# Hybrid layer: row copies of the diagonal blocks as two fp32r products, and a later place for the value transposes

### Which function is being tuned?

```python
lower = jnp.where(strict, bc[..., :, None] * kk * decay, 0.0)
eye = jnp.eye(CHUNK, dtype=jnp.float32)
rhs = jnp.concatenate([vc * bc[..., None], kc * (bc * jnp.exp(gcum))[..., None]], axis=-1)
sol = lax.linalg.triangular_solve(lower + eye, rhs, left_side=True, lower=True, unit_diagonal=True)
u, w = sol[..., :dv], sol[..., dv:]
...
for e in range(N_EXPERTS):
    hid = jax.nn.silu(t @ w_expert_gate[e]) * (t @ w_expert_up[e])
    out = out + combine[:, e:e + 1] * (hid @ w_expert_down[e])
```

### What was edited?

The blocks `own` are split into a high fp32r part (a ScalarE copy) and a low one (a VectorE subtraction), and each row copy becomes two fp32r products, with the high and with the low part, added up in the same place of the bank; `pick` is now fp32r. On TensorE the four value transposes move from ahead of `gate(1, 3)` to behind the first four pairs of rows; on VectorE the scaling of the values moves from ahead of `own_blocks(0)` to between the eighth and the ninth step of the first recursion.

```diff
+        pick = parts("pick", R_U + GRP * T, SB - 1, P)
+        R_MASK = top[0] + 6 * P
+        R_REC = R_MASK + P + NB + SB
+        own_lo, own_hi = (parts(f"own{i}", R_REC + i * HG * SB, HG * SB) for i in range(2))
...
-        pick = at(R_U + GRP * T, SB - 1, P)
...
                     b = begin(("row", grp, pr), ("rec_mul", grp * (SB - 1) + min(2 * pr + 2, SB - 1)))
-                    wait(pe, "own_ready", grp + 1)
+                    wait(pe, "own_ready", 3 * grp + 3)
                     wait(pe, "consts", 8 + CF)
                     for k in range(2 * pr, min(2 * pr + 2, SB - 1)):
-                        ins = pe.matmul(b[:, (k % 2) * HG * SB:(k % 2 + 1) * HG * SB], pick[:, k, :],
-                                        own[0].rearrange("p a s -> p (a s)"), start=True, stop=True)
+                        o = b[:, (k % 2) * HG * SB:(k % 2 + 1) * HG * SB]
+                        pe.matmul(o, pick[:, k, :], own_hi, start=True, stop=False)
+                        ins = pe.matmul(o, pick[:, k, :], own_lo, start=False, stop=True)
                     end(ins, ("row", grp, pr), "gram_mm")
...
             prep(2)
             prep(3)
+            gate(1, 3)
+            row_copies(0, range(NPR // 2))
             for p in range(NP):
                 wait(pe, "silu_ready", 2 * NP + p + 1)
                 tok_tr(vT, p, ("vtok", p), ("vtok_ready", p + 1), "vtok_tr")
-            gate(1, 3)
-            row_copies(0, range(NPR // 2))
             gate(1, 4)
             row_copies(0, range(NPR // 2, NPR))
...
+            def own_high(grp):
+
+                act.wait_ge(S["own_ready"], 3 * grp + 1)
+                act.activation(own_hi, own[0].rearrange("p a s -> p (a s)"), ACT.Copy).then_inc(S["own_ready"], 1)
...
             decay(2)
             decay(3)
+            own_high(0)
             gate_d(3)
...
             gate_d(6)
+            own_high(1)
             act.wait_ge(S["dw_done"], CF)
...
                         link(ins) if b < NB - 1 else ins.then_inc(S["own_ready"], 1)
-
-            def recursion(grp):
+                v.wait_ge(S["own_ready"], 3 * grp + 2)
+                whole = own[0].rearrange("p a s -> p (a s)")
+                TT(own_lo, whole, own_hi.bitcast(F32), ALU.subtract).then_inc(S["own_ready"], 1)
+
+            def recursion(grp, between=None):
...
                 for k in range(SB - 1):
+                    if k == SB // 2 and between is not None:
+                        between()
...
-            for p in range(NP):
-                src = ready(v, ("vtok", p))
-                tell(TT(vtok[:, :, p * P:(p + 1) * P].rearrange("p c (h d) -> p c h d", h=2),
-                        src.rearrange("p (c h d) -> p c h d", c=NT, h=2),
-                        bc(nk[:, :, 2 * p:2 * p + 2].unsqueeze(3), [P, NT, 2, DK]), ALU.mult), "vtok_ready")
+            def tokens():
+
+                for p in range(NP):
+                    src = ready(v, ("vtok", p))
+                    tell(TT(vtok[:, :, p * P:(p + 1) * P].rearrange("p c (h d) -> p c h d", h=2),
+                            src.rearrange("p (c h d) -> p c h d", c=NT, h=2),
+                            bc(nk[:, :, 2 * p:2 * p + 2].unsqueeze(3), [P, NT, 2, DK]), ALU.mult), "vtok_ready")
 
             own_blocks(0)
             dw(3)
-            recursion(0)
+            recursion(0, tokens)
```

More of the change, by code:

```diff
@@ L202, in hybrid_layer @@
         mean_w = at(take(P), P)
-        R_MASK = take(7 * P + 24)
+        assert take(7 * P + 24) == R_MASK
         pair_m = at(R_MASK, P)
@@ L206, in hybrid_layer @@
         eye_c = at(R_MASK + P + NB, SB)
-        R_REC = R_MASK + P + NB + SB
         own = [at(R_REC + i * HG * SB, HG, SB) for i in range(1)]
         inv_c = [at(R_MASK + 7 * P + 24 - HG * SB, HG, SB)]
-        assert R_REC + HG * SB <= R_MASK + 7 * P + 24 - HG * SB
+        assert R_REC + 2 * HG * SB <= R_MASK + 7 * P + 24 - HG * SB
         Sst = at(take(NP * P), NP, P)
```

### Where does the old version spend its time?

How to read it: one execution, slowest core, us unless ns; L and a number is a source line. 1 busy time by engine, 2 the same in 40 slices (tenths; PEclk the granted TensorE clock), 3 DMA queues, 4 the chain that set the end, 5 groups by cost and what they waited for, 6 DMA issues and landing times.

```text
span 881.3 us, 11391 instructions
## 1 busy us (share of the span) xinstructions
PE 788.6 (89%) x4174; PEld 605.9 (69%) x4174; DVE 558.0 (63%) x746; ACT 476.4 (54%) x665; POOL 264.3 (30%) x173
## 2 busy tenths in 40 slices
PE   3999999989897999999999936999999999999940
PEld 2688888878776988877754534677777777777720
DVE  5159879896733224443422173998898888888827
ACT  7122764734445425444311133888888888888823
POOL 2045434323321404323510002243443543442100
PEclk9899999999998969899999976999999999999985
DMA  8814320300202002045461093799999999998206
GB/s 243 289 65 152 118 94 3 132 13 27 105 13 78 20 1 96 1 165 218 149 268 68 24 354 116 265 367 369 358 379 366 363 369 342 343 358 350 81 27 271
DMA packets 50839, 163.46 MB, mean 185 GB/s; under 512 B 11320, under 2 KB 15432, under 8 KB 42350
## 3 DMA queue, kind: packets, MB, share of 16 engines
q1 hardware_dynamic: 43566, 154.47, 46.9%
q0 software_dynamic: 7232, 8.43, 2.9%
HBM read 154.48 MB, written 25.17 MB: 204 GB/s over the span
## 4 chain that ended last, share of the span: by engine, by line
PE 76%; DMA 9%; DVE 5%; ACT 3%; SPq 2%; issue 2%; POOL 1%; POOLq 0%; ACTq 0%; DVEq 0%
PE bank L396 19%; PE bank L398 18%; PE bank L397 18%; PE bank L750 6%; DMA wgu<-in_w_expert_up_dram 5%; DMA h2T_keep<-arena 3%; PE bank L795 2%; PE bank L508 1%; PE bank L669 1%; PE bank L562 1%; DVE arena L2070 1%; ACT gu_hi L1493 1%; PE bank L539 1%; PE bank L529 1%; PE bank L689 1%
## 5 line engine op out<-in xcount | busy, mean ns | idle before, releaser
L1896 DVE TENSOR_TENSOR gu_lo<-wgu,gu_hi 128x2048 fp32r<-128x2048 f32 x64 | 146.4, 2288 | 26.6 <-ACT gu_hi L1493 26.5
L1057 POOL TENSOR_TENSOR w_lo<-arena,w_hi 128x1024 fp32r<-128x1024 f32 x36 | 85.6, 2383 | 243.3 <-ACT w_hi L1188 243.3
L1493 ACT ACTIVATE gu_hi<-wgu 128x2048 fp32r<-128x2048 f32 x64 | 122.1, 1910 | 26.6 <-DMA wgu<-in_w_expert_up_dram 15.0
L396 PE MATMUL bank<-h_hi,w_hi 128*128 128x512 f32 x320 | 130.3, 407 | 0.4 <-DVE arena L1719 0.4
L397 PE MATMUL bank<-h_lo,w_hi 128*128 128x512 f32 x320 | 127.6, 399 | 0.0
L398 PE MATMUL bank<-h_hi,w_lo 128*128 128x512 f32 x320 | 127.3, 398 | 0.0
L1144 POOL DMA_INDIRECT arena<-h_rows,row_idx x32 | 77.9, 2435 | 107.4 <-DVE row_idx L1967 88.1
L396 PE MATMUL bank<-gu_hi,heT_hi 128*96 128x512 f32 x256 | 103.5, 404 | 3.5 <-DVE heT_lo L1991 2.6
L398 PE MATMUL bank<-gu_hi,heT_lo 128*96 128x512 f32 x256 | 101.7, 397 | 0.0
L397 PE MATMUL bank<-gu_lo,heT_hi 128*96 128x512 f32 x256 | 101.2, 395 | 0.0
L1150 POOL DMA_INDIRECT y_rows<-arena,row_idx x32 | 41.9, 1309 | 182.5 <-ACT arena L1532 182.5
(11 more groups left out here) (301 smaller groups left out, 1359.6 us busy)
## 6 DMA issues: line engine op xcount, KB each, us to landing
wgu<-in_w_expert_gate_dram SPq DMA_DIRECT2D x32, 1024.0 KB, 9.3
wgu<-in_w_expert_up_dram SPq DMA_DIRECT2D x32, 1024.0 KB, 19.7
wd<-in_w_expert_down_dram SPq DMA_DIRECT2D x32, 1024.0 KB, 14.6
arena<-in_w_in_dram SPq DMA_DIRECT2D x8, 2048.0 KB, 8.6
arena<-in_x_dram SPq DMA_DIRECT2D x8, 512.0 KB, 6.8
arena<-in_w_in_dram SPq DMA_DIRECT2D x4, 1024.0 KB, 10.4
y_rows<-arena SPq DMA_DIRECT2D x8, 512.0 KB, 10.7
arena<-in_w_out_dram SPq DMA_DIRECT2D x2, 2048.0 KB, 7.9
```

What stands on the lines that cost most here:

```text
L396: pe.matmul(o, wh, xh, start=first, stop=False)
L1057: gp.tensor_tensor(as_raw(w_lo[pslot(s)], s), raw(s), as_raw(w_hi[pslot(s)], s).bitcast(F32), ALU.subtract)\
L1493: act.activation(gu_hi[j % 2][:, :, ks, :], wgu[j][:, :, ks, :], ACT.Copy)\
L1896: TT(gu_lo[j][:, :, ks, :], wgu[j][:, :, ks, :], gu_hi[j % 2][:, :, ks, :].bitcast(F32), ALU.subtract)\
```

### What were the times without the change?

| | us |
|---|---|
| median of three runs (lowest to highest) | 886.28 (884.06 to 888.0) |
| profiled execution | 883.04 |
| its span in the trace | 881.3 |
| TensorE matmuls busy | 788.6 (89%) |
| VectorE busy | 558.0 (63%) |
| ScalarE busy | 476.4 (54%) |
| GpSimd busy | 264.3 (30%) |

### What did the forecast say?

TensorE and VectorE were taken to hand the chain to each other around the change. The terms +1.9 + 1.0 - 3.0 us came close to zero, so no change, 886.2 us, range 880.5 to 891.5 us.

### What happened to the run time?

Change in run time: +0.88%.

The change makes the kernel slower: 892.22 us against 884.19 us (medians of 16 runs each, lowest to highest 886.62 to 893.87 against 878.77 to 888.0). The ratio is 1.0088 with a 95% interval of 1.0067 to 1.0109, which is 7.8 us.

The account below looks back on a forecast made before the run.

Parts of the forecast that it names:

- +1.9 us in the first group of heads: First group: second half of the rows ends near 204.5 instead of 202.6 us, about 1.9 us later despite faster rows.
- the split: Behind each group's blocks: a ScalarE copy and a VectorE subtraction come in, together about 1.0 us a group.
- faster row copies: Both groups: sixty fp32 records become sixty at half the time, saving 6.4 us, 3.2 us a group; 3.0 in second-group sum.
- The bank wait: First recursion: three transposes, then the fifth gate projection, wait for banks; last release near 197 us, projection ending near 203.
- The clock: Slower side: TensorE's new idle time, some 4 us twice, lowers its clock; a gate projection costs another 5 us, 891 us; slower 0.25.

### Why was the prediction wrong?

The forecast was no change, 886.2 us, as the sum of +1.9 us in the first group of heads, +1.0 us for the split in the second and -3.0 us for its faster row copies. The kernel took 892.22 us against 884.19 us. The main cause is the new place of the value transposes: behind the first row copies, three of them and the gate projection after them take banks of PSUM that the VectorE recursion still reads, so TensorE waits step by step for the recursion. Putting only that projection ahead of the transposes, with all else of the change kept, brought the stretch up to the fifth head back from 4.69 us later than before to 1.13 us earlier, and the ratio from 1.0088 to 1.0021. The two fp32r products with the transposes left in their old place measured 1.0009, the new place with the fp32 products kept 1.0038.

No term of the sum came out. Up to the fifth head the kernel lost 4.69 us instead of 1.9 us. In the second group the split cost 2.35 us instead of 1.0 us, and the faster row copies, the term that missed most, won 0.46 us instead of 3.0 us. The step that failed in all of them is that the sum took every piece at the time it takes undisturbed: it put the fall of TensorE's clock, which the prediction itself named, and the work of GpSimd beside VectorE at nothing.

- **The bank wait: right in kind, too small in size.** The prediction named this wait and put the release of the bank near 197 us; it came at 198.20 us. The recursion began late: it stands behind the two steps of the split, and the VectorE copy that starts it took 1.69 us. That copy takes 0.28 us where GpSimd is idle, and took 0.40 us in the kernel before, where a GpSimd operation ended 0.26 us after it began. Here a GpSimd subtraction ran from 189.76 to 192.14 us and the copy ended right after it. With the transposes moved and nothing split, that GpSimd operation is over before the copy, the copy took 0.28 us, and the bank was free at 195.94 us.
- **The clock: named as the rival, and it happened.** The prediction kept it out of the sum. TensorE was idle for 3.36 us ahead of the first row copies, since the two extra steps between VectorE and ScalarE hold them back while the gate projection that used to run there now runs earlier. Then came row copies, transposes and short waits, and the granted clock was 0.67 of full speed in 190 to 200 us, where it was 1.00 before: the lower of its two levels, 1.2 against 2.4 GHz, for part of that time. The first sixteen fp32r products took 0.21 us each instead of 0.12 us at the higher level, so that the first half of the rows gained next to nothing (3.55 us against 3.69 us). The first eight products of the gate projection took 0.43 us and more instead of 0.23 us, and the whole projection 7.32 us, where the forecast had about 6 us and the kernel before 5.48 us. With the idle time filled by products that nobody reads, the clock stayed at 1.00 there and 1.55 us of the 4.69 us came back. The Trainium skill ("TensorE: Matmul & The Clock Gate", section "What's actually happening") says that the clock has two levels and follows how busy the engine has been; this trace agrees on the two levels, with products of one shape 0.23 and 0.43 us apart in the same projection.
- **The faster row copies: right at full clock, absent without it.** The prediction halved the time of a row copy. At the higher level an fp32r product of 128x256 took 0.12 us where the fp32 record took 0.216 us, so the second half of the first group gained 1.4 us (1.66 against 3.02 us). But nearly half of the sixty products ran at the lower level, with no gain over the fp32 records at the higher one. In the second group the rows were to give 3.0 us; from the first awaited row to the next gate projection 0.46 us was won (12.42 against 12.88 us), because twelve rows ran at 0.21 us and the mean's products behind them took 4.26 instead of 3.43 us.
- **The split: mis-sized in the second group.** It was put at 1.0 us. ScalarE's copy took 0.42 us, as meant, but VectorE's subtraction took 1.87 us, not 0.43 us as in the first group; the way from the start of the block sums to the ScalarE copies of the transposed blocks grew from 6.20 to 8.55 us, 2.35 us. GpSimd was in the middle of a subtraction from 232.85 to 235.19 us, and VectorE's ended at 235.47 us. The Trainium skill ("SBUF — State Buffer", section "Who interferes with whom") says that a VectorE instruction with two inputs in SBUF contends with a GpSimd instruction that reads SBUF, and that the later of the two waits until the first is done. The traces agree: 1.87 to 1.96 us in the four kernels with the split, each time with a GpSimd subtraction begun 0.7 to 0.8 us before, and each time at an end 0.3 us behind the end of that one.

Added up: +4.69 us in the first group, where +1.9 us was forecast, and +2.27 us from there to the end of the second group's rows, where -2.0 us was forecast. The 2.27 us are the 2.35 us of the split, less 0.46 us, and 0.39 us between the two stretches that the prediction had no term for. Together they are 6.96 us in one execution of each kernel, where the ratio of all runs gives 7.8 us; what lies behind that stretch was not followed. What makes the clock fall in the second group is open as well: filling the idle time ahead of the first four rows did not stop it, and with the transposes moved and nothing split it fell there behind the same two waits, 0.69 and 1.59 us, behind which it stayed up in the kernel before. That GpSimd holds VectorE's copy and subtraction is read from their times side by side; no run took the GpSimd operation away.

### What carries over to other kernels?

Where buffers are handed out in turn, moving a piece of work also changes which buffer everything behind it gets: write down the buffer of each job and its last reader before and after the move, and put a job that depends on a slow reader behind those that do not. A faster product that leaves its engine waiting can lose its gain to the clock, so ask of each new idle stretch what runs right behind it. A small step put on a chain between two engines should be sized with what the other engines run at that moment, not by its duration alone.

### What did the runs show of the hardware?

- A VectorE copy of 128x256 fp32 within SBUF took 1.68 to 1.72 us instead of 0.28 us when a GpSimd subtraction had begun 0.8 us before it, and a VectorE subtraction of two SBUF operands of that size 1.87 to 1.96 us instead of 0.43 us; VectorE operations with one operand in PSUM and one in SBUF kept their time beside GpSimd: the block sums of 128x256 took 0.50 us each both in the first group, with GpSimd idle, and in the second, where GpSimd was busy from 227.88 to 235.19 us.
- The clock of TensorE stood at its higher level through the rows after 2.04 us of idle time in the kernel before; it fell during the rows after 2.45 us with the transposes moved and nothing split and after 2.98 us with the split and nothing moved, and was low from the start or nearly so after 3.36 us with the whole change. These idle times alone do not decide it: in the second group of heads twelve rows behind a wait of 1.59 us took 2.86 us at a granted clock of 1.00 before and 4.54 us at 0.83 with the transposes moved, with the same waits ahead of them in both.
